# Differential attention between the blocks of its own input projection

### Which function is being tuned?

```python
def diff_attention(h, w_in, lq1, lk1, lq2, lk2, subln_w, w_out, rel_table, lambda_init):
    qkv = h @ w_in
    q, k, v = jnp.split(qkv, 3, axis=-1)
    q = q.reshape(B, S, DA_HEADS, 2, DA_HEAD_DIM)   # 8 heads, 2 maps each, 64 wide
    k = k.reshape(B, S, DA_HEADS, 2, DA_HEAD_DIM)
    v = v.reshape(B, S, DA_HEADS, DA_V_DIM)         # 128 wide
...
    for blk in range(S // Q_BLOCK):                 # 2 blocks of 128 queries
...
        logits = jnp.einsum('bqhmd,bkhmd->bmhqk', qb, kb).astype(jnp.float32) * scale + bias
        logits = jnp.where(dist >= 0, logits, -jnp.inf)
        p = jax.nn.softmax(logits, axis=-1)
        attn = p[:, 0] - lam * p[:, 1]
        outs.append(jnp.einsum('bhqk,bkhd->bqhd', attn.astype(vb.dtype), vb))
    o = jnp.concatenate(outs, axis=1)
    o = rmsnorm(o, subln_w) * (1.0 - lambda_init)
    return o.reshape(B, S, DA_HEADS * DA_V_DIM) @ w_out
```

### What was edited?

- The weight loads of `d_in` are put into another order (`D_COLS`): q, k and v of a pair of heads come soon after one another. Four pairs of blocks are value blocks (`tok` kind), the other 16 are q and k blocks.
- Values are computed token-major: the activations are the stationary operand and 256 weight columns stream, so the transposes through `dz` are gone. The factor 1/rms of the tokens is then per partition and comes from two tiny matmuls (`d_rstd_tokens`).
- The tiles of attention are put between the blocks, by tables of steps: scores in steps 5 to 8 and 11 to 22, outputs in steps 8 to 11 and 20 to 23. Probabilities wait in ten buffers (two before).
- The two maps of a tile share one PSUM bank, one half each. The scores of map 0 and map 1 are separate pieces of PE's program, and the second waits for the first to be complete. The projection cycles over three banks (four before).
- The last heads (outputs 12 to 15, norms of heads 5 to 7) run between partial products of the first two blocks of the output projection.

```diff
-    add("d_in", "std", 3 * KB, 2)
+    add("d_in", "std", 4, 2)
+    add("d_v0", "tok", 2, 2)
+    add("d_qk", "std", 12, 2)
+    add("d_v1", "tok", 6, 2)
...
-        MAP_BANK = ((0, 1), (2, 5))
-        D_FLIP_AT = (4, 7)
-        D_T_BANK = 3
-        O_BANK = (6, 7)
+        D_COLS = ((0, 0), (1, 0), (2, 0), (0, 1), (1, 1), (0, 2), (1, 2), (0, 3), (1, 3), (2, 1), (2, 2), (2, 3))
...
+        D_V_AT = (5, 19, 21, 23)
+        D_S_AT = (5, 6, 7, 8, 11, 12, 13, 14, 15, 16, 17, 18, 19, 20, 21, 22)
+        D_O_AT = (8, 9, 10, 11, 20, 20, 21, 21, 22, 22, 23, 23)
+        D_H_AT = D_O_AT[1::2]
+        D_FLIP_AT = (3, 5)
+        D_STEPS = 3 * KB
+        D_S_BANK, D_T_BANK = 5, 3
+        O_BANK = (6, 7, 6, 7, 6, 7, 5, 3)
...
+            for s in range(D_STEPS):
+                if s == 3:
+                    dve.wait_ge(Z["d_rt"], 1)
+                    V.tensor_copy(d_rt[:, :], PS[:, MISC, 0:TS]).then_inc(Z["d_rtok"], 1)
+                if s == 4:
+                    d_lambda()
+                for hd in tiles_at(D_H_AT, s - 2):
+                    d_scale(hd)
+                for n in tiles_at(D_S_AT, s - 1):
+                    dve.wait_ge(Z["d_bias"], n // 8 + 1)
                     d_max(n)
...
+                for n in tiles_at(D_S_AT, s - 2):
+                    d_prob(n)
+                for hd in tiles_at(D_H_AT, s - 3):
+                    d_y_low(hd)
+                for z in tiles_at(D_QK_AT, s):
+                    if z >= 4:
+                        dve.wait_ge(Z["d_lo"], z - 3)
+                    dve.wait_ge(w_used, B["d_in"] + s + 1)
+                    mul(d_z(z), PS[:, bank("d_in", s), 0:S], rstd[:, 0:S]).then_inc(psum_read, 1)
+                for p in tiles_at(D_V_AT, s):
+                    d_read_values(p)
+                if s < D_STEPS - 1:
+                    split_lo(B["d_in"] + s + RING)
+                for z in tiles_at(D_QK_AT, s - 1):
+                    dve.wait_ge(Z["d_hi"], z + 1)
+                    V.tensor_tensor(zb(dzl, D_QK[z]), d_z(z), f32(zb(dzh, D_QK[z])), ALU.subtract).then_inc(Z["d_lo"], 1)
...
-            def d_values(half):
-
+            def d_values_in(j):
+
+                b = B["d_in"] + j
+                half = 0 if j + 1 in D_V_AT else 1
+                pe.wait_ge(w_lo, b + 1)
                 for a in range(TS):
-                    for f in range(KB // 2):
-                        c = (half * (KB // 2) + f) * S + a * P
-                        last = nc.tensor.transpose(PS[:, 6 + a, f * P:(f + 1) * P], dz[:, c:c + P], ident[:, :])
-                last.then_inc(Z["d_vt"], 1)
...
+                    for kk in range(KB // 2):
+                        k = half * (KB // 2) + kk
+                        first, final = k == 0, k == KB - 1
+                        w_h, w_l = (w[b % RING][:, kk * 2 * P:(kk + 1) * 2 * P] for w in (whi, wlo))
+                        mm(dst, at(xh, k, rows), w_h, start=first, stop=False)
+                        mm(dst, at(xh, k, rows), w_l, start=False, stop=False)
+                        last = mm(dst, at(xl, k, rows), w_h, start=False, stop=final)
+                last.then_inc(w_used, 1)
...
+            def d_scores(n, m):
 
                 hd, i = n // TS, n % TS
...
+                if m:
+                    pe.wait_ge(Z["d_s"], 2 * n + 1)
+                else:
+                    if i == 0:
+                        pe.wait_ge(Z["d_lo"], 4 * (hd // 2) + 4)
+                    if n >= 1:
+                        pe.wait_ge(Z["d_max"], n)
+                rows = slice(DV * m, DV * m + DV)
+                dst = PS[:, D_S_BANK, m * S:(m + 1) * S]
...
+            for s in range(D_STEPS):
+                if s in D_QK_AT:
+                    linear("d_in", s, xh, xl, LAST, x_blocks(4) if s == 0 else None)
+                else:
+                    d_values_in(s)
...
+                for n in tiles_at(D_O_AT, s):
+                    d_output(n)
+                for n in tiles_at(D_S_AT, s):
+                    d_scores(n, 0)
+                for hd in tiles_at(D_H_AT, s - 1):
+                    d_squares(hd)
+                for n in tiles_at(D_S_AT, s - 2):
+                    d_transpose(n)
+                for n in tiles_at(D_S_AT, s):
+                    d_scores(n, 1)
+            for j in range(2):
+                d_out(j, range(3))
+            d_transpose(15)
+            for n in range(12, 15):
+                d_output(n)
+            d_squares(5)
+            for j in range(2):
+                d_out(j, range(3, 4))
+            d_output(15)
+            d_squares(6)
+            for j in range(2):
+                d_out(j, range(4, 5))
+            d_squares(7)
+            for k in range(5, KB):
+                for j in range(2):
+                    d_out(j, range(k, k + 1))
+            for j in range(2, KB):
+                d_out(j, range(KB))
             mlp(2, LAST)
```

More of the change, by code:

```diff
@@ L176, in build @@
     with ExitStack() as ctx:
+        D_PT = 10
         def sb(name, shape, dt=F32, at=ctx):
@@ L229, in build @@
         with ExitStack() as s:
-            dz = sb("dz", [P, KB * S], F32, s)
+            d_rt = sb("d_rt", [P, TS], F32, s)
             dzh, dzl = sb("dzh", [P, 2 * KB * S], F32R, s), sb("dzl", [P, 2 * KB * S], F32R, s)
@@ L235, in build @@
             d_sm, d_e = sb("d_sm", [P, 2, 2, S], F32, s), sb("d_e", [P, 3, 2, S], F32, s)
-            d_a, d_pT = sb("d_a", [P, 3, S], F32, s), sb("d_pT", [P, 2, S], F32, s)
+            d_a, d_pT = sb("d_a", [P, 3, S], F32, s), sb("d_pT", [P, D_PT, S], F32, s)
             d_st = sb("d_st", [P, 5, 2 * HEADS * TS], F32, s)
@@ L281, in raw_view @@
                 return r[:, :].rearrange("p (k c) -> p k c", k=KB // 2)[:, :, j * 2 * P:(j + 1) * 2 * P]
+            if kind == "tok":
+                return std(r[:, :])[:, j * (KB // 2):(j + 1) * (KB // 2), :]
             return r[:, 0:(CQB if kind == "uq" else CKVB) * 2 * P]
@@ L292, in part_view @@
                 return std(r[:, :])[:, :, 0:64].rearrange("p k (a c) -> p k a c", a=2)[:, :, :, 0:ML_HEADS]
-            if kind == "half":
+            if kind in ("half", "tok"):
                 return r[:, :].rearrange("p (k c) -> p k c", k=KB // 2)
@@ L336, in bank @@
         def bank(stage, o):
+            if stage == "d_in":
+                return o % 3
             return (O[stage] + o + 1) % PSR
@@ L392, in d_z, with tiles_at @@
             return (act_r, act_s)[j // 2 % 2][:, j % 2, 0:S]
+        def tiles_at(table, s):
+            return [n for n, at_step in enumerate(table) if at_step == s]
         def a_tile(n):
@@ L422, in mlp @@
                         load(G[f"dn{m}"] + jj, w[:, :, bass.ds(i * (4 * P) + ng * 2 * P, 2 * P)], i * 16)
[L424 to L428, removed]
             wa = d["w_in_attn"][0]
@@ L450, in _ @@
             mlp(1)
-            thirds("d_in", d["attn_w_in_2"][0])
+            linear("d_in", d["attn_w_in_2"][0], [third * D + 2 * P * p for third, p in D_COLS])
             linear("d_out", d["attn_w_out_2"][0], range(0, D, 2 * P))
@@ L713, in _ @@
             norm(4, LAST)
[L714 to L726, removed]
             def d_exp(n):
@@ L739, in d_prob_t @@
                 act.wait_ge(Z["d_t"], n + 1)
[L740 to L750, removed]
-                    d_exp(n)
[L752 to L771, removed]
@@ new lines, in d_prob_t, with d_square, d_rstd @@
+                if n >= D_PT:
+                    act.wait_ge(Z["d_o"], n - D_PT + 1)
+                A(d_pT[:, n % D_PT, 0:w], PS[:, D_T_BANK, 0:w], ACT.Copy).then_inc(Z["d_pt"], 1)
+            def d_square(hd):
+                act.wait_ge(Z["d_o"], 2 * hd + 2)
+                if hd >= 2:
+                    act.wait_ge(Z["d_ss"], hd - 1)
+                A(d_sq[:, hd % 2, :], PS[:, O_BANK[hd], 0:S], ACT.Square).then_inc(Z["d_osq"], 1)
+            def d_rstd(hd):
+                act.wait_ge(Z["d_ss"], hd + 1)
+                if hd >= 2:
+                    act.wait_ge(Z["d_res"], hd - 1)
+                A(d_rs[:, hd % 2, :], PS[:, MISC, 0:S], ACT.Ln, bias=lam[:, 7:8], scale=1.0 / P).then_inc(Z["d_ln"], 1)
+                act.wait_ge(Z["d_ln"], hd + 1)
+                A(d_rs[:, hd % 2, :], d_rs[:, hd % 2, :], ACT.Exp, scale=-0.5).then_inc(Z["d_rs"], 1)
@@ new lines, in d_y_hi @@
+            def d_y_hi(hd):
+                act.wait_ge(Z["d_res"], hd + 1)
+                A(at(yh, hd, LAST), d_o[:, hd % 2, :], ACT.Copy).then_inc(Z["y_hi"], 1)
+            for s in range(D_STEPS):
+                for n in tiles_at(D_S_AT, s - 3):
+                    d_prob_t(n)
+                for hd in tiles_at(D_H_AT, s - 1):
+                    d_square(hd)
+                for hd in tiles_at(D_H_AT, s - 2):
+                    d_rstd(hd)
+                for hd in tiles_at(D_H_AT, s - 3):
+                    d_y_hi(hd)
+                if s < D_STEPS - 1:
+                    split_hi(B["d_in"] + s + RING)
+                for half in tiles_at(D_FLIP_AT, s - 1):
```

(218 more changed lines are left out.)

6 lines of the change are left out of this document (4 added, 2 removed).

### What does the profiler show before the change?

One profiled execution on the slowest core, in us unless ns is written; L12 is line 12 of the kernel. 1 busy time (PEld: TensorE's weight loads), 2 busy tenths in 40 slices (PEclk: granted clock), 3 DMA queues, 4 the chain that ended last, 5 costly groups with the idle time before them and its releaser, 6 DMA issues.

```text
span 1299.4 us, 24336 instructions
## 1 busy us (share of the span) xinstructions
PE 1246.4 (96%) x8344; PEld 1133.4 (87%) x8344; DVE 904.1 (70%) x1567; ACT 712.1 (55%) x1283; POOL 245.9 (19%) x271
## 2 busy tenths in 40 slices
PE   7999999999999999999999889999999798999996
PEld 5988889999999888888899668888889797888885
DVE  5778875554567987866566778876568657778564
ACT  4647655654444566654454666664446666666441
POOL 3000022210001034410000003441015401443010
PEclk9999999999999999999999889999999898999998
DMA  7414236555456565555555315554646334665540
GB/s 218 146 34 137 88 101 190 173 184 194 163 162 206 184 195 185 184 181 194 192 179 182 97 31 182 183 188 164 223 132 195 98 106 131 189 191 194 186 138 33
DMA packets 202390, 205.70 MB, mean 158 GB/s; under 512 B 6080, under 2 KB 199734, under 8 KB 202314
## 3 DMA queue, kind: packets, MB, share of 16 engines
q1 hardware_dynamic: 200053, 203.12, 48.8%
q10 hardware_dynamic: 2260, 1.58, 0.4%
HBM read 203.61 MB, written 1.06 MB: 158 GB/s over the span
## 4 chain that ended last, share of the span: by engine, by line
PE 83%; DVE 7%; ACT 5%; issue 3%; POOL 1%; DMA 0%; DVEq 0%; ACTq 0%; SPq 0%; POOLq 0%
PE PS L1607 31%; PE PS L1608 16%; PE PS L1601 10%; PE PS L1602 10%; PE PS L1603 10%; ACT whi L481 1%; DVE wlo L914 1%; PE PS L1822 1%; PE PS L1757 1%; PE PS L1800 1%; ACT x L515 1%; DVE tmp L935 1%; PE PS L1809 0%; DMA vrow_b<-in_v_rows_b 0%; PE PS L2028 0%
## 5 line engine op out<-in xcount | busy, mean ns | idle before, releaser
L914 DVE TENSOR_TENSOR wlo<-raw,whi 128x1024 fp32r<-128x1024 f32 x370 | 453.2, 1232 | 195.9 <-ACT whi L481 194.2
L481 ACT ACTIVATE whi<-raw 128x1024 fp32r<-128x1024 f32 x370 | 389.2, 1054 | 348.2 <-PE PS L1608 227.8
L1607 PE MATMUL PS<-x,whi 128*128 128x512 f32 x832 | 291.4, 395 | 0.0
L1601 PE MATMUL PS<-x,whi 128*128 128x256 f32 (+2 forms) x928 | 270.1, 291 | 7.1 <-DVE x L891 6.0
L1607 PE MATMUL PS<-hid,whi 128*128 128x512 f32 x768 | 268.0, 395 | 0.1
L1602 PE MATMUL PS<-x,whi 128*128 128x256 f32 (+2 forms) x928 | 266.3, 287 | 0.0
L1603 PE MATMUL PS<-x,wlo 128*128 128x256 f32 (+2 forms) x928 | 265.0, 286 | 0.0
L1608 PE MATMUL PS<-x,wlo 128*128 128x256 f32 x832 | 234.4, 282 | 0.0
L1608 PE MATMUL PS<-hid,wlo 128*128 128x256 f32 x768 | 213.2, 278 | 0.0
L1487 POOL TENSOR_TENSOR acc<-acc,sq 128x256 f32<-128x256 f32 (+2 forms) x72 | 59.1, 821 | 706.2 <-ACT sq L519 343.7
L1607 PEld LDWEIGHTS PS<-x,whi 128*128 128x128 f32 x832 | 156.3, 188 | 35.6
(11 more groups left out here) (289 smaller groups left out, 1648.2 us busy)
## 6 DMA issues: line engine op xcount, KB each, us to landing
raw<-in_mlp_w SPq DMA_DIRECT2D x64, 1024.0 KB, 5.3
raw<-in_w_mlp_up SPq DMA_DIRECT2D x32, 1024.0 KB, 5.4
raw<-in_w_mlp_down SPq DMA_DIRECT2D x32, 1024.0 KB, 4.9
raw<-in_w_in_conv SPq DMA_DIRECT2D x12, 1024.0 KB, 5.2
raw<-in_attn_w_in SPq DMA_DIRECT2D x12, 1024.0 KB, 5.2
raw<-in_mlstm_w_in SPq DMA_DIRECT2D x12, 1024.0 KB, 5.3
raw<-in_w_in_attn SPq DMA_DIRECT2D x9, 1024.0 KB, 6.0
raw<-in_w_out_attn SPq DMA_DIRECT2D x4, 1024.0 KB, 5.3
```

The costliest lines, as they stand in the source:

```text
L481: A(part_view(whi, b), raw_view(b), ACT.Copy).then_inc(w_hi, 1)
L914: V.tensor_tensor(part_view(wlo, b), raw_view(b), f32(part_view(whi, b)), ALU.subtract).then_inc(w_lo, 1)
L1601: mm(dst, whi_b, xs_hi, start=first, stop=False)
L1607: mm(dst.rearrange("p (a t) -> p a t", a=2), std_cols(whi[b % RING], k), xs_both, start=first, stop=False)
```

### What were the times without the change?

| what | value |
|---|---|
| median of 3 runs | 1299.9 us (1297.44 to 1302.04) |
| the profiled execution: time / span | 1301.16 us / 1299.4 us |
| PE matmul busy over the span | 1246.4 us (96%), 8344 instructions |
| VectorE busy | 904.1 us (70%) |
| ScalarE busy | 712.1 us (55%) |
| chain that ended last, by engine | PE 83%, DVE 7%, ACT 5%, issue 3% |
| mean granted TensorE clock | 0.978 of full |

### Did it help?

About level: a run takes 0.45% less time than it did.

| kernel | median us | ratio to before, 95% interval |
|---|---|---|
| before | 1300.92 (1297.1 to 1305.16, 18 runs) | |
| after | 1294.78 (1289.69 to 1298.48, 18 runs) | 0.9955 (0.9944 to 0.9967) |

The account below looks back on a forecast made before the run. TensorE was taken to bound the kernel while the projection streams, but not behind it. About 16.5 us leave the path, 4 us of scores and 2 us of idle tail come in: net 10.5 us off, 1289 us (1281 to 1297 us).

Parts of the forecast that it names:

- TensorE's waits: Behind the projection, waits for VectorE's probabilities, scaled heads and copied values: about 8.5 us leave, plus about 1 us of smaller ones.
- The value transposes: Behind the projection: the transposes of values leave TensorE's path, 2.1 us.
- The lower clock: Low clock leaves the path: 3 us behind the attention (27 us at 0.89) and 2 us inside it.
- The scores: Attention tiles: with map 1 waiting for map 0, 0.25 us more for each of 16 tiles, 4 us added.
- The projection: Projection blocks: cost the same, since token-major values need as many matmuls.
- VectorE as the strongest way to fail: Steps with a tile: stretched to 5.5 us, kernel about 1306 us; thought 1 to 3 us at most; slower: chance 0.05.
- The tail: End of attention, norms of heads 5 to 7 one behind the other beside small partial products: 2 us idle time.

### Why was the prediction right in direction and too large in size?

**The main cause of the outcome.** The change filled TensorE's waits and kept its clock up, and gave back more than half of that in TensorE's own work: 9.1 us in the scores and 3.2 us in the projection and the small matmuls around it. With 11 of the 16 tiles' maps put side by side again in the changed kernel (map 1 in a bank lent from the outputs, with the waits that guard this bank), it took 1289.04 us, ratio 0.9912 to before instead of 0.9955, and the stretch from the projection to the end of the output projection fell from 134.34 to 128.30 us (140.96 us before the change). The sums below are of that stretch, from one trace of each kernel; TensorE's time is counted from the start of one matmul to the start of the next.

**TensorE's waits: right, a little low.** With the heads put between the blocks of the projection, I counted 9.5 us of waits removed and 2 us of new idle time in the tail, 7.5 us net. The idle time fell from 11.52 to 2.74 us, 8.8 us. The token-major values didn't do it: with them alone, and the heads still behind the projection, the kernel took 1300.94 us, nothing gained, and its idle time was 11.9 us.

**The value transposes: right in size (2.1 us forecast, 1.82 us measured), but worth nothing by themselves.** In the kernel with only that part changed they left the path, and a wait of 2.5 us for the first tile's softmax stood in their place.

**The lower clock: right in kind, low in size.** I had 5 us. The granted clock was 0.84 in the 41.6 us of attention and 0.92 in the 24.46 us of output projection: it stood at the lower level, 1.2 GHz, for 10.2 us behind three waits of 2.2 us together, and again for 6.8 us behind four waits of 2.9 us together. After the change it is at the upper level of 2.4 GHz in the whole stretch, and TensorE waits in it for 2.7 us in all. The length of the longest wait doesn't tell the two apart: it was 1.4 us in both kernels, and the clock didn't fall behind it. In sum, outputs, probability transposes, square sums and output projection together took 43.68 us of TensorE before and 37.70 us after, 6.0 us less. Scores before had taken 0.69 us a tile on average against 0.55 us in stretches at full clock, 2.3 us more: 8.3 us in all. This isn't the clock's alone. Set against matmuls of their kind at full clock in the same trace, those that ran at the lower level took about 6.6 us longer (an estimate). The rest is mainly in the outputs: also at full clock they followed one another after 168 ns before and after 124 ns in the changed kernel, where more of them stand together.

**The scores: the step that failed.** I said that a tile's six score matmuls, 0.55 us side by side, would cost 0.25 us more when map 1 waits for map 0, 4 us in all. They took 17.88 us for 16 tiles, 1.12 us each: 0.57 us more, 9.1 us. My 0.25 us was an estimate with no measured row behind it. The traces show two things that had to be counted. Side by side, map 1 (partitions 64 to 127) costs hardly any time beside map 0 (partitions 0 to 63); in series its three matmuls stream one by one. And as a separate piece it pays for entry and exit: the first matmul of a piece was followed by the next after 0.22 us, not 0.12, and the last one by other work after 0.20 us. Which of the two costs what is read from these spacings; no run parts them. Transposes that stand ahead of such a piece pay as well: with 11 tiles side by side they took 2.65 instead of 4.09 us. The Trainium skill, "TensorE: Matmul & The Clock Gate", in its part 3 on packing small matmuls, says that matmuls in different row groups of the array run concurrently; the trace agrees, with six matmuls in 0.55 us against three in 0.54 us. Why the change had to part the maps when it gave them one bank is in the Trainium skill, "PSUM — Partial Sum Buffer", section on PSUM bank collisions: different row tiles can't write one bank at the same time, and software has to order them. No run here shows such a collision; every kernel either waited or used two banks. Read together: saving a bank made the maps serial.

**The projection: a cost that I set to zero.** The matmuls are as many, but each time attention work comes between two blocks the first matmul of the next block is followed only after 0.23 us. The projection's time rose from 69.51 to 71.78 us; with token-major values and no work between the blocks it took 69.24 us, so the rise is from the work in between. The matmuls for the factors per token, the norm and the biases add 0.9 us. Together 3.2 us against none forecast.

**The sum.** Forecast: 7.5 + 2.1 + 5 - 4 = 10.6 us. Measured: 8.8 + 1.8 + 8.3 - 9.1 - 3.2 = 6.6 us. The undersized and the forgotten cost miss by 8.3 us (5.1 and 3.2); more gain from clock and waits than I had offset 4.6 us of it, and the transposes lack 0.3 us. Without this offset the change would have gained about 2 us: that the direction came out right owes something to it.

**VectorE as the strongest way to fail: rightly thought small.** I gave it 1 to 3 us, outside the sum. TensorE never waits for VectorE inside the steps after the change, and with 11 tiles side by side, when the steps are shorter, it waits 1.2 us in all.

**The tail.** For the last heads' norms, one behind the other, I left 2 us idle; 1.4 us stood. Putting partial output products between the last heads, a part of the change that looks important, brought 1.3 us in the stretch: with that part undone the kernel took 1296.01 us against 1295.08 us beside it, a difference that the medians alone don't separate.

### What carries over to other kernels?

When work is moved into another stream's gaps, price it again as a fragment: with its entry and exit, and with what it ran beside and no longer can. Matmuls of 64 partitions were half price here only where a pair was issued together and wrote two PSUM banks, so the bank count of the new schedule is a term of the sum; here, lending the idle output banks to 11 tiles brought back 6.0 us in the stretch. And a piece that disappears (here 1.8 us of transposes) gains nothing if it only stood in a wait that is then bare.

### What did the runs show of the hardware?

- Six score matmuls of 256 columns over 64 partitions took 0.55 us with the two halves of the partitions side by side, and 0.54 us for three of them alone: the second half was free.
- A matmul behind a change of work was followed by the next after 0.20 to 0.23 us instead of 0.12 us, also at full clock.
- One wait of 2.1 us in a stream otherwise dense was followed, 1.2 us behind its end, by 3.4 us at a granted clock of 0.50; with that wait removed the same stretch ran at 1.00. A wait of 1.4 us in the same kernels was followed by no fall.
- Executions of the changed kernel ranged from a span of 1288.0 us at a mean clock of 0.990 to 1296.8 us at 0.983. The two traced ones differ by 3.9 us, of which 0.03 us in the changed stretch and 3.5 us behind it: one trace's span says less than its stage.
